# One transposing DMA of twelve blocks for both chunks' probabilities, and the gate's tanh ahead of the sinks' exponential

## The diff under test

The two P buffers become halves of one, as do the two PT buffers; the transposes of a tile become one DMA of twelve blocks (three in step 0, as before), issued when the second chunk's exponentials are done; one semaphore takes the place of two. The exponentials of a tile's first chunk wait for the whole transpose of the tile before, those of the second chunk wait for none. On ScalarE gate_tanh(s + 1) stands ahead of sink_exp(s).

```diff
-        P = [sb1("P%d" % i, [128, 768], BF16) for i in range(2)]
-        PT = [sb1("PT%d" % i, [128, 6, 128], BF16) for i in range(2)]
+        Pall = sb1("Pall", [128, 1536], BF16)
+        PTall = sb1("PTall", [128, 12, 128], BF16)
+        P = [Pall[:, cc * 768:(cc + 1) * 768] for cc in range(2)]
+        PT = [PTall[:, cc * 6:(cc + 1) * 6, :] for cc in range(2)]
...
-        def n_PT(s, cc):
-            return 16 * (s + 1 if cc == 0 else s)
+        def n_PT(s):
+            return 16 * (s + 1)
...
             def swa_values(s):
...
-                for cc in chunks_of(s):
-                    if s == NS - 1:
-                        pe.wait_ge(v_tr, TR["P%d" % cc])
-                    else:
-                        pe.wait_ge(d_PT[cc], n_PT(s, cc))
+                if s == NS - 1:
+                    pe.wait_ge(v_tr, TR["P1"])
+                else:
+                    pe.wait_ge(d_PT, n_PT(s))
...
             def exps(s, cc):
                 ci = chunk_index(s, cc)
                 act.wait_ge(v_nm, ci + 1)
-                if n_PT(s, cc) > 16:
-                    act.wait_ge(d_PT[cc], n_PT(s, cc) - 16)
+                if s >= 1 and cc == 0:
+                    act.wait_ge(d_PT, n_PT(s - 1))
...
-                sink_exp(s)
                 if nxt:
                     gate_tanh(s + 1)
+                sink_exp(s)
...
-            def P_transpose(s, cc):
-                sp.wait_ge(a_ex, chunk_index(s, cc) + 1)
+            def P_transpose(s):
+                sp.wait_ge(a_ex, chunk_index(s, chunks_of(s)[-1]) + 1)
                 if s >= 1:
                     sp.wait_ge(p_pv, s)
-                nb = 3 if s == 0 else 6
-                sp.dma_start_transpose(out=PT[cc][:, 0:nb, :], in_=P[cc][:, 0:nb * 128]).then_inc(d_PT[cc], 16)
+                nb = 3 if s == 0 else 12
+                sp.dma_start_transpose(out=PTall[:, 0:nb, :], in_=Pall[:, 0:nb * 128]).then_inc(d_PT, 16)
...
                 sq_transposes(s + 1)
-                P_transpose(s, 0)
-                if s >= 1:
-                    P_transpose(s, 1)
+                P_transpose(s)
                 qk_transpose(s + 1)
```

More of the change, by code:

```diff
@@ L313, in build_nc @@
         d_x = [sem("d_x%d" % i) for i in range(3)]
-        d_rtab, d_xb, d_xT, d_qkT, d_sq, d_PT, d_mr, d_ms, d_st, d_rets = (pair(n) for n in (
-            "d_rtab", "d_xb", "d_xT", "d_qkT", "d_sq", "d_PT", "d_mr", "d_ms", "d_st", "d_rets"))
+        d_rtab, d_xb, d_xT, d_qkT, d_sq, d_mr, d_ms, d_st, d_rets = (pair(n) for n in (
+            "d_rtab", "d_xb", "d_xT", "d_qkT", "d_sq", "d_mr", "d_ms", "d_st", "d_rets"))
+        d_PT = sem("d_PT")
         d_os, d_ck, d_ckT, d_cv, d_kvs, d_kvp, d_retp, d_y = (sem(n) for n in (
@@ L998, in P_copy @@
                 dve.wait_ge(p_tr, TR["P%d" % cc])
-                dve.tensor_copy(PT[cc][:, :, :], PBb[B_SWA[cc]][:, 0:768].rearrange("p (b q) -> p b q", b=6)).then_inc(v_tr, 1)
+                dve.tensor_copy(PT[cc], PBb[B_SWA[cc]][:, 0:768].rearrange("p (b q) -> p b q", b=6)).then_inc(v_tr, 1)
             def o_copy(s):
```

## The program it belongs to

```python
def post_block(x, mix, w_out, ...):
    x = layer_norm(ALPHA * x + mix @ w_out, ln1_w, ln1_b)
    h = jnp.square(jax.nn.relu(x @ w_up))            # D_FF = 4096
    return layer_norm(ALPHA * x + h @ w_down, ln2_w, ln2_b)

rq, rk, rv, rg, sq, sk, sv = in_proj(x, pos, w_in)   # 1024 -> 2816, rotary on q and k
o_ret, s_new = retention(rq, rk, rv)                 # 4 heads of 128, decaying state
ret  = silu(rg) * group_norm(o_ret)                  # the gate
s    = sq @ sk.T * 64 ** -0.5                        # 8 query heads, 2 kv heads, three chunks of 64 keys
p    = softmax(concat([s, sink]))[..., :-1]          # a learned sink in the denominator
swa  = p @ sv
y    = post_block(x, concat([ret, swa]), w_out, ...)
```

## The kernel as it stood

| what | value |
|---|---|
| time, 3 runs | 887.73, 892.84, 938.84 us; median 892.84 |
| profiled execution, slowest core (core 4) | span 891.5 us, clock 0.939 |
| spans of all cores in it | 876.1 to 891.5 us |
| busy share of the span | PE 84%, DVE 45%, POOL 48%, ACT 30% |
| chain that ended last | PE 50%, SPq 12%, DMA 11%, DVE 10%, issue 8%, POOL 6%, ACT 3% |
| DVE busy in the mixer, 138 to 300 us, per 18 us | 13.42 to 15.50 us |
| PE waits for PT from 100 to 360 us | 15.2 us, 11 times, longest 2.3 us |
| start of the swaT transposes, us | 121.80, 138.33, 155.26, 174.02, 191.33, 208.49, 225.94, 242.80, 260.75, 278.29, 294.68, 311.24, 327.81, 344.35 |
| issue to landing, median us | sqT 2.4, mixT 2.5, swaT 2.7, PT 3.2, xT 3.3, qkT 3.3, skT 3.7 |
| execution from 400 to 891 us (MLP) | PE busy 452.92 of 491.00 us |

### Profiler output for the unedited kernel

The page is one execution under the profiler, slowest core; times in us unless marked ns, Lnnn a source line. Parts: engine busy times, 40 slices in busy tenths (PEclk is TensorE's granted clock), DMA queues, the critical chain, the costliest instruction groups (busy, mean ns, idle before and its releaser), DMA issues.

```text
span 891.5 us, 14284 instructions; the slowest of 8 cores (876.1 to 891.5 us)
## 1 busy us (share of the span) xinstructions
PE 750.5 (84%) x4240; PEld 369.3 (41%) x4304; DVE 404.2 (45%) x955; ACT 268.3 (30%) x591; POOL 427.6 (48%) x504
## 2 busy tenths in 40 slices
PE   1354699888899886698889999999999999989873
PEld 0121244444444443253435555454544455444331
DVE  0113478877788887314102212112121121577875
ACT  0111735554555554231331111121211112133131
POOL 6312256766577578561754243432434323256464
PEclk9668899999999999699999999999999999999987
DMA  8999836556776649931388034400245100021121
GB/s 113 163 214 166 170 75 138 111 118 128 151 124 115 143 90 102 128 68 36 48 125 130 19 48 61 66 17 1 26 57 82 27 1 1 1 78 72 47 111 79
DMA packets 145962, 76.82 MB, mean 86 GB/s; under 512 B 107936, under 2 KB 135616, under 8 KB 145888
## 3 DMA queue, kind: packets, MB, share of 16 engines
q1 hardware_dynamic: 116240, 48.41, 26.9%
q0 software_dynamic: 29648, 27.50, 21.8%
HBM read 64.16 MB, written 9.47 MB: 83 GB/s over the span
## 4 chain that ended last, share of the span: by engine, by line
PE 50%; SPq 12%; DMA 11%; DVE 10%; issue 8%; POOL 6%; ACT 3%; DVEq 0%; POOLq 0%; ACTq 0%
PE pb L648 22%; PE pb L630 22%; DMA WA<-w_in 5%; DMA xT<-xb 3%; PE pb L576 3%; PE pb L401 3%; SPq L1567 2%; SPq L1554 2%; SPq L1537 2%; DVE lst L1113 2%; SPq L1540 1%; DVE yacc L1104 1%; DMA swaT<-o_sb 1%; DMA x1T<-x1bf 1%; DVE lst L1083 1%
## 5 line engine op out<-in xcount | busy, mean ns | idle before, releaser
L1433 POOL TENSOR_TENSOR hT<-hr 128x384 bf16<-128x384 bf16 (+2 forms) x160 | 156.8, 986 | 250.6 <-ACT hr L822 249.7
L401 PE MATMUL pb<-WA,xT 128*128 128x512 bf16 (+3 forms) x785 | 184.7, 381 | 57.5 <-DMA xT<-xb 29.8
L630 PE MATMUL pb<-x1T,WA 128*128 128x384 bf16 (+2 forms) x1114 | 206.4, 345 | 15.1 <-ACT hr L822 13.3
L822 ACT ACTIVATE hr<-pb 128x384 bf16<-128x384 f32 (+2 forms) x160 | 82.2, 516 | 336.1 <-PE pb L630 320.3
L1104 DVE TENSOR_TENSOR yacc<-yacc,pb 128x512 f32<-128x512 f32 (+1 forms) x102 | 69.2, 686 | 199.4 <-PE pb L648 199.3
L630 PEld LDWEIGHTS pb<-x1T,WA 128*128 128x128 bf16 x1120 | 109.9, 99 | 109.4 <-issue 25.5
L401 PEld LDWEIGHTS pb<-WA,xT 128*128 128x128 bf16 (+1 forms) x816 | 79.1, 103 | 137.4 <-issue 73.8
L648 PE MATMUL pb<-WB,hT 128*128 128x512 bf16 (+1 forms) x533 | 121.4, 387 | 5.9 <-DVE yacc L1104 3.5
L648 PE MATMUL pb<-WA,hT 128*128 128x512 bf16 (+1 forms) x532 | 117.5, 379 | 0.6
L648 PEld LDWEIGHTS pb<-WB,hT 128*128 128x128 bf16 (+1 forms) x544 | 53.6, 99 | 72.6 <-issue 12.5
L648 PEld LDWEIGHTS pb<-WA,hT 128*128 128x128 bf16 (+1 forms) x544 | 53.0, 98 | 63.9 <-issue 0.8
(11 more groups left out here) (142 smaller groups left out, 741.6 us busy)
## 6 DMA issues: line engine op xcount, KB each, us to landing
yacc<-xp SPq DMA_DIRECT2D x16, 512.0 KB, 4.0
y_p<-yacc SPq DMA_DIRECT2D x16, 512.0 KB, 2.7
WA<-w_up POOLq DMA_DIRECT2D x14, 512.0 KB, 7.6
WA<-w_in POOLq DMA_DIRECT2D x5, 1024.0 KB, 29.7
WA<-w_down POOLq DMA_DIRECT2D x8, 512.0 KB, 6.2
WB<-w_down POOLq DMA_DIRECT2D x8, 512.0 KB, 5.5
yacc<-w_out POOLq DMA_DIRECT2D x1, 2048.0 KB, 49.0
yacc<-w_out POOLq DMA_DIRECT2D x2, 1024.0 KB, 58.2
```

The costliest lines, as they stand in the source:

```text
L401: ins = pe.matmul(PB[BANK[name]][0:R, 0:c1 - c0], lhsT=xT[s % 2][:, kc, 0:R], rhs=w_in_sb(name)[:, kc, :], start=(kc == 0), stop=(kc == 7))
L630: ins = pe.matmul(PB[up_bank(fc)][:, 0:ncol], lhsT=wup(bi, fc // 2)[:, kc, fc % 2 * 128:fc % 2 * 128 + 128], rhs=x1T[b][:, kc, :], start=( ...
L822: act.activation(hr[n % 2][:, 0:ncol], PB[up_bank(fc)][:, 0:ncol], AF.Relu).then_inc(a_hr, 1)
L1433: TT(hT[u % 2][:, fc, 0:ncol], hr[n % 2][:, 0:ncol], hr[n % 2][:, 0:ncol], op=ALU.mult).then_inc(g_hT, 1)
```

## Expected

In the mixer stage SyncE's queue and a chain through DVE and POOL were taken to set the pace in turns. Gains of 6.4 us (queue) and 1.5 us (tanh) gave 892.8 - 7.9, about 885 us, range 876 to 895.

## Measured

Faster: a run takes 0.64% less time than it did.

The kernel takes 887.25 us (median of 10 runs) against 893.02 us before; the ratio is 0.9936, 95% interval 0.9913 to 0.9958. So the change is worth some 5.7 us. The medians are over all executions, the ratio over the fast ones alone: in some executions, such as one of 988.48 us, the cores of one die ran at a lower clock (0.79 to 0.82 there).

What follows compares the result with a forecast made beforehand.

Steps and rivals of the forecast that it cites:

- The queue is the path in the middle turns: Mixer stage, about 155 to 295 us: SyncE's queue sets the pace, issuing transposing DMAs one behind the other, 17.2 us a turn.
- Twelve blocks are issued in 1.2 to 1.3 us, so the queue is relieved of 1.3 us a tile: SyncE's queue: issue cost does not depend on blocks, so one merged P transpose replaces two that took 2.58 us.
- The gain is capped by the other chain at 16.6 us a turn, 8 x 0.8 = 6.4 us: Eight mixer turns can fall from 17.4 us only to the 16.6 us of the chain through DVE and POOL, gaining 6.4 us.
- The 17.4 us: Length of a mixer turn before the change that the forecast started from: 139.4 us over 8 turns.
- Tanh ahead gives at least 0.44 us in some 7 turns, half of it kept, 1.5 us: Chain-set turns: tanh no longer waits behind the sinks' exponential for GpSimd's ts; up to 3 us, half counted as VectorE is busy.
- the two terms: The forecast's gains: 6.4 us from the relieved queue in eight turns and 1.5 us from the earlier tanh, together 7.9 us.
- Twelve blocks land some 1 us later than six, so PT is ready about when it was: P transposes: the second half of the data leaves 1.3 us earlier, which makes up for landing some 1 us later.
- TensorE only follows: Mixer stage: TensorE does not set the pace; it waits 15.2 us in all for PT, 11 times.

## Review

### Why the prediction was right, and which terms were mis-sized

The forecast was 885 us with a range of 876 to 895 us; measured were 887.25 us, a ratio of 0.9936 (0.9913 to 0.9958), thus 5.7 us gained where 7.9 were forecast.

**The main cause** is that a turn of the mixer stage ended on one of two things of nearly the same length, and the change shortened both. One is the time that SyncE's queue needs to issue one transposing DMA behind the other, the other the chain from GpSimd's ts over the sinks' exponential to the gate's tanh. In the eight middle turns, where the queue has more to issue, it took both parts: they last 138.08 us before and 133.51 us after (medians over the cores), but 137.30 us with the merge alone and 139.06 us with the earlier tanh alone. With everything of the change kept and one more tiny transposing DMA issued per tile, they were back at 138.31 us. In the first two and last three turns the tanh did it: they fell from 33.47 and 49.68 to 32.45 and 48.35 us, and with the merge alone they stayed at 33.47 and 49.69 us. Alone, the merge gave a time ratio of 0.9958 and the earlier tanh 0.9968, each just clear of 1.

**"The queue is the path in the middle turns."** Right for the core it was read from, and only in part for the kernel. On that core the chain of waits was on the queue for 101 of the 135 us from 155 to 290 us, and the queue itself waited for only 2.5 us. This is the case that the Trainium skill describes in "Perfetto Trace Analysis", section "What 'DMA-bound' means": the issuing engine's track is solid DMA slices, and what is seen there is the making of descriptors and not the movement of data. The traces agree: an issue of 1.2 to 1.5 us with next to no data was enough to lose the gain. On two more cores the queue had 99 and 72 us of the chain, on the other five at most 40 us, and there VectorE and GpSimd, or TensorE, had more of it. That fits what the merge alone did: it shortened the eight turns by only 0.8 us. With tanh already ahead, the queue was the path on every core (69 to 119 us), and there the merge took the turns from 139.06 to 133.51 us.

**"Twelve blocks are issued in 1.2 to 1.3 us, so the queue is relieved of 1.3 us a tile."** Mis-sized, and it is the first term of the sum that was too large. The twelve blocks took 1.44 us at the least, and the transpose behind them 1.57 us instead of 1.23. Two P transposes and the one of qkT reached from 200.58 to 204.53 us before, 3.95 us; the merged one and qkT reach from 141.61 to 144.77 us after, 3.16 us. Over the middle turns of all cores the medians are 3.97 and 3.23 us. So 0.7 to 0.8 us a tile was relieved, not 1.3. The prediction took one to eight blocks, whose issue lasts equally long, as proof for twelve.

**"The gain is capped by the other chain at 16.6 us a turn, 8 x 0.8 = 6.4 us."** The cap was right: with the merge alone the median middle turn took 16.6 us. The term was much too large for what it was counted for: the merge alone took 0.8 us off the eight turns, 138.08 to 137.30 us. The 17.4 us came from the one core shown, whose eight middle turns took 139.42 us, while the cores' median was 138.08. And one of the eight turns, with the decode tile's extra transposes, took 18.8 us on that core and did not get shorter (19.0 us before and 19.2 us after, medians), though the 8 x 0.8 us counts on it; the other seven, down to 16.6 us each, leave an estimated 4.5 us on that core. The 4.6 us that the middle turns gave with both parts are not this term either, since they need the lower cap that the earlier tanh made.

**"Tanh ahead gives at least 0.44 us in some 7 turns, half of it kept, 1.5 us."** The direction was right, the cause too, and the size about right: the five turns at the ends gave 1.4 us with the tanh alone and 2.3 us with both parts. What the forecast did not count is that the cap of 16.6 us was this very chain. With tanh ahead it fell to 16.0 us, so that the relieved queue could use more of its relief: the middle turn's median is 16.4 us with both parts, 16.6 with the merge alone, 16.9 with tanh alone. So the two terms do not simply add up, and that their sum of 7.9 us came near the measured 5.7 is in part luck: one was too large, and what the two parts gave only together was left out. But tanh came some 1.6 us earlier in a late turn (7.4 us behind the start of the swaT transposes before, 5.8 us after), and the turn only got 0.5 us shorter, as the next limit was near: exponentials and the scaling of v on ScalarE, then TensorE. The rows: tanh before (core 4, whose swaT transposes start at 311.24 us), then swaT and tanh after (core 3).

```profile
318.65 0.60 ACT L776 ACTIVATE gw<-pb 128x512 f32<-128x512 f32 x1
...
302.31 2.42 SPq L1569 DMA_TRANSPOSE swaT<-o_sb  x2
...
308.10 0.64 ACT L778 ACTIVATE gw<-pb 128x512 f32<-128x512 f32 x1
```

**"Twelve blocks land some 1 us later than six, so PT is ready about when it was."** Right: 4.3 us from issue to landing against 3.2, and TensorE's wait for PT from 100 to 360 us did not grow: the median of the cores fell from 7.1 to 4.6 us, and on the core shown before from 15.2 to 4.7 us.

**"TensorE only follows."** True in the mixer stage on the core it was read from and on five others, no longer after: TensorE has 520 us of the whole chain where it had 451 us (medians of the cores), and in late turns the chain runs over the output projection and the projections. Leaving out the load of the rotary table, which took another 0.4 us from the queue in each turn, shortened no turn (16.4 us in the median with it and without it).

What stays open: how the 5.7 us divide between the two parts. The two ratios have intervals of 0.3% to each side. The turns are of one execution of each kernel, and they account for less than the times do: with the merge alone the 13 turns were 0.6 us shorter, while the time fell by 3.8 us (0.9 to 6.5 us). The times alone also cannot tell the kernel with the tiny transpose added (0.9952) from the whole change (0.9936); that loss is seen in the turns and in the chain of waits.

### What to carry to other kernels

Where the chain of waits stays on an issuing queue, count the issues, not the bytes: one transposing DMA for two is worth what it takes off the queue, and what the instruction behind it gives back has to be counted too. When two limits lie within half a microsecond of each other in a turn of 17 us, a change of one ends at the other; look for the second before sizing the first, as here tanh behind an unrelated wait was the cap of the merge, and do not add up what the two are worth. And take the length of a stage and what sets it from all cores, not from the slowest one: here the queue had 101 us of a 135 us stretch of the chain on one core, and on another nothing.

### What the runs showed of the hardware

The issue of a transposing DMA mostly took 1.2 us, for one, four, six and eight blocks alike (medians 1.19 to 1.25 us), and at the least 1.1 to 1.2 us for 16 rows. Of twelve blocks it took 1.44 us or more, and whatever stood behind it was held up: qkT took 1.57 us, and a transpose of 16 rows 1.50 us in the median when it was put there, while qkT, one place further, was back at 1.23 us. The tiny transpose where it is first behind the large one (line 1561, duration ns min/median/max):

```profile
L1561 SPq DMA_TRANSPOSE lmv<-ident_sb x15: 1104/1496/2068, 101.6 to 351.5; - x15
```

So the transpose of twelve blocks costs a part of its price in the next instruction's row. What in the queue holds it up was not tried.
